# A group's coefficients and up row numbers: made ahead of the next group's first dot, or behind it

**Profile.** The page is one execution under the profiler, slowest core; times in us unless marked ns, Lnnn a source line. Parts: engine busy times, 40 slices in busy tenths (PEclk is TensorE's granted clock), DMA queues, the critical chain, the costliest instruction groups (busy, mean ns, idle before and its releaser), DMA issues.

```text
span 831.3 us, 5768 instructions; the slowest of 8 cores (818.0 to 831.3 us)
## 1 busy us (share of the span) xinstructions
PE 567.2 (68%) x2328; PEld 194.1 (23%) x2328; DVE 230.6 (28%) x409; ACT 61.9 (7%) x155; POOL 127.9 (15%) x132
## 2 busy tenths in 40 slices
PE   2876686998876676676666775676754556777566
PEld 0321241443421121121111221222211112222122
DVE  1000010120000000000010000036838677799855
ACT  0200010021000000010000000101001110111100
POOL 0000000000000000000000000001425466477521
PEclk9899999999899999999899999999896779899668
DMA  8999999999999999999999999999999999999984
GB/s 271 345 341 340 343 345 341 343 342 341 339 342 344 345 346 343 348 350 345 339 344 346 348 342 347 349 346 327 347 341 335 327 336 324 335 327 292 334 313 138
DMA packets 33450, 276.23 MB, mean 332 GB/s; under 512 B 11779, under 2 KB 12035, under 8 KB 12299
## 3 DMA queue, kind: packets, MB, share of 16 engines
q1 hardware_dynamic: 14992, 207.63, 72.5%
q0 software_dynamic: 18432, 68.24, 24.5%
HBM read 341.32 MB, written 0.52 MB: 411 GB/s over the span
## 4 chain that ended last, share of the span: by engine, by line
DMA 77%; PE 14%; issue 5%; DVE 2%; POOL 1%; SPq 0%; ACT 0%; POOLq 0%; DVEq 0%
DMA slot_pair<-stream 59%; DMA slot_pair<-up,up_rows 9%; PE bank L391 8%; DMA slot_pair<-down,expert 5%; DMA home_keys<-down,expert 4%; PE bank L466 3%; PE bank L652 3%; DVE products_b L1048 1%; POOL slot_pair L374 1%; PE h_rows L641 0%; SPq L323 0%; DVE x L1073 0%; DVE gate L1072 0%; DVE dots L1048 0%; PE h_rows L583 0%
## 5 line engine op out<-in xcount | busy, mean ns | idle before, releaser
L391 PE MATMUL bank<-slot_pair,cond_rep 128*64 128x512 f32 x768 | 200.3, 668 | 109.5 <-DMA slot_pair<-stream 109.5
L652 PE MATMUL bank<-slot_pair,diag 128*64 128x512 f32 x480 | 125.8, 683 | 73.6 <-DMA slot_pair<-up,up_rows 73.6
L391 PE MATMUL bank<-slot_pair,h_t 128*64 128x512 f32 x448 | 111.8, 648 | 40.2 <-DMA slot_pair<-stream 39.0
L391 PEld LDWEIGHTS bank<-slot_pair,cond_rep 128*64 128x64 f32 x768 | 57.3, 152 | 245.8 <-issue 123.6
L360 POOL DMA_INDIRECT home_xr<-down,expert x6 | 6.1, 1012 | 574.4 <-DVE expert L1022 572.4
L652 PEld LDWEIGHTS bank<-slot_pair,diag 128*64 128x64 f32 x480 | 42.7, 157 | 155.9 <-issue 150.2
L374 POOL DMA_INDIRECT slot_pair<-up,up_rows x64 | 63.3, 989 | 87.4 <-PE bank L652 51.8
L391 PEld LDWEIGHTS bank<-slot_pair,h_t 128*64 128x64 f32 x448 | 33.5, 146 | 113.5 <-issue 69.3
L831 DVE TENSOR_TENSOR small<-h_rows,vec 128x8 f32<-128x8 f32 x8 | 1.0, 165 | 168.3 <-PE h_rows L410 168.3
L391 PE MATMUL bank<-slot_pair,m_t 128*64 128x512 f32 x128 | 34.2, 682 | 16.0 <-DMA slot_pair<-stream 15.9
L924 DVE TENSOR_TENSOR gate<-gate,bank 128x512 f32<-128x512 f32 x2 | 1.4, 688 | 96.7 <-PE bank L391 96.7
(11 more groups left out here) (179 smaller groups left out, 353.7 us busy)
## 6 DMA issues: line engine op xcount, KB each, us to landing
slot_pair<-stream SPq DMA_DIRECT2D x97, 2048.0 KB, 32.6
xr<-x_rows SPq DMA_DIRECT2D x1, 1024.0 KB, 14.2
pool_wt<-pool_w SPq DMA_DIRECT2D x1, 1024.0 KB, 34.1
keys<-keys_t SPq DMA_DIRECT2D x1, 1024.0 KB, 33.7
slot_pair<-up,up_rows POOLq DMA_INDIRECT x64, 18.9
vec<-vec_in SPq DMA_DIRECT2D x1, 488.5 KB, 4.4
slot_pair<-down,expert POOLq DMA_INDIRECT x22, 23.9
out<-x SPq DMA_DIRECT2D x1, 256.0 KB, 2.1
```

Of the source, the lines that this page charges most:

```text
L391: mm = pe.matmul(bank[b][h * T:(h + 1) * T, :], lhs(cc), w[:, c, h, :], start=(cc == 0 and not opened), stop=(cc == 2 * count - 1))
L652: mm = pe.matmul(bank[g][h * T:(h + 1) * T, :], lhs, rows[:, h * BANK:(h + 1) * BANK], start=first, stop=last)
```

**Starting point.**

| | before |
|---|---|
| median time (3 runs) | 832.84 us |
| the profiled execution's own time | 833.08 us |
| its span (slowest core) | 831.3 us |
| spans of the cores | 818.0 to 831.3 us |
| PE / DVE / ACT / POOL busy | 567.2 / 230.6 / 61.9 / 127.9 us |
| moved by DMA | 276.23 MB, 332 GB/s in the mean |
| of this by the gathers' queue | 18432 packets, 68.24 MB |
| chain that ended last | DMA 77%, PE 14%, issue 5%, DVE 2% |

**Computes.**

```python
def peer_ffn(h, w_query, sub_keys, expert_down, expert_up):
    ...                                   # product keys: idx, gate (n_tok, 8, 16)
    def block(args):
        hb, ib, gb = args
        u = expert_down[ib]
        a = jnp.einsum('td,thkd->thk', hb, u)
        act = jax.nn.gelu(a, approximate=False) * gb
        vv = expert_up[ib]
        return jnp.einsum('thk,thkd->td', act, vv)
```

**Patch.** The call of `weighted(k)` moves from behind the last dot of group k to behind the first dot of group k+1. That of the last group stays behind the last dot. Nothing else is touched: operations, gathers, their order and all waits are the same.

```diff
@@ -1047,8 +1047,9 @@
                     dve.tensor_tensor_reduce(products[n % 2][:, :], down_row[s][:, :], h2_rows[:, :], 1.0, 0.0,
                                              ALU.mult, ALU.add, accum_out=dots[:, n:n + 1]).then_inc(dots_done, 1)
-                    if n % PER == PER - 1:
-                        weighted(n // PER)
+                    if n >= PER and n % PER == 0:
+                        weighted(n // PER - 1)
+                weighted(PICK_GROUPS - 1)
```

**Outcome.** Change in run time: +0.27%.

| | before | changed |
|---|---|---|
| median time | 834.38 us (21 runs, 832.5 to 837.0) | 836.40 us (21 runs, 834.3 to 839.0) |
| ratio | | 1.0027, 95% interval 1.0018 to 1.0036 |
| profiled execution, own time | 833.08 us | 837.51 us |
| its span, slowest core | 831.3 us (core 1) | 835.7 us (core 2) |
| span of core 2 | 829.5 us | 835.7 us |

The account below looks back on a forecast made before the run. It took the DMA transfers to set the time nearly everywhere, except a gap near 750 us and the tail. Plus 3 us, plus half a microsecond in the tail, minus about 1 us gave 2.4 us: 835.2 us, between 831.8 and 839.0.

Parts of the forecast that it names:

- VectorE saves 0.27 us a group, but only where it waits for no row: VectorE's wait for the gelu goes, paying only in some five groups around the gap near 750 us: at most 1.5 us.
- the sum: Plus 3 us and half a microsecond in the tail, minus about 1 us saved on VectorE: 2.4 us, 835.2 us.
- GpSimd's first late up gather moves from 714.64 to about 720 us, the next to 730, and it stays some 3 us late: Up gathers on GpSimd: first 5.4 us later, that at 727.02 to about 730, then 3 us late as TensorE waits shrink.
- The first sum: When the first late up gather's numbers come: about 716.23 + 2.29 + 0.85 = 719.4 us, so it starts near 720.
- Around the gap near 750 us the idle time of the DMA engines grows by up to 3 us: At the gap, about 1.8 us idle before, the queue can't hide GpSimd's lateness: up to 3 us more idle time.
- Up to 720 us the queue is deep enough to hide the delay: Before the gap near 750 us, enough rows are queued up to 720 us to hide GpSimd's later gathers.
- The tail costs 0 to 1 us: Gathers at 792.22 go out near 799, with rows still queued until about 805: 0 to 1 us.
- The way to the other side: Queue hides the delay throughout, down buffers come free sooner, the gap shrinks: about 831.5 us; faster by over 0.2%: chance 0.15.

**Why the prediction was right in direction and size, and where a step missed.**

Main cause of the outcome: GpSimd waits longer for a group's up row numbers before it gathers, and so do the down gathers that stand behind. The numbers come a dot later, and where VectorE waits for that dot's down row, later by that wait as well. The transfers then run dry. With GpSimd alone made to wait for the next group's first dot, and VectorE and ScalarE left as before, the kernel took 0.29% longer (0.17 to 0.40%), against 0.27% (0.18 to 0.36%) for the change. The loss arises in groups 7 to 12 of the 16: with these alone made late it was 0.45% (0.28 to 0.62%), with those ahead or behind alone nothing that can be told from zero.

- *VectorE saves 0.27 us a group, but only where it waits for no row.* The idle time ahead of the coefficients is gone in the trace, and the time is longer all the same. The saving of about 1 us in the sum was never measured by itself. The kernel where only GpSimd waits lacks it and takes the same time within the interval, so it isn't seen, and intervals of about 1 us to either side couldn't show it.
- *GpSimd's first late up gather moves from 714.64 to about 720 us, the next to 730, and it stays some 3 us late.* They came at 717.81 and 727.88. The first sum took over the moment at which the down row landed before (716.23 us); it landed by 714.04 now. So only 0.9 us of lateness were left at the second. Then it grew on this core: the first up gathers of later groups, 758.14 and 768.22 us before, start at 764.98 and 775.05, 6.8 us later. The prediction had GpSimd's waits for TensorE shrink; here two gathers between wait 3.35 and 3.08 us for an up buffer, where the longest such wait before was at most 1.16 us. What holds these buffers longer wasn't traced. In the mean of the 8 cores the lateness in groups 8 to 12 is 1.0 to 2.4 us, so the 3 us are too much for the mean and too little for the worst core.
- *Around the gap near 750 us the idle time of the DMA engines grows by up to 3 us.* On the core that is slowest after the change it grew from 2.3 to 5.3 us between 740 and 770 us. In the mean of the cores it grew by 0.4 us there, and by 2.1 us from 600 to 800 us. With groups 8 to 12 alone late the kernel took 0.30% longer (0.12 to 0.47%), so a loss in these groups is real.
- *Up to 720 us the queue is deep enough to hide the delay.* This step failed. With group 7 alone late, the group whose numbers were ready at 711.3 us before (core 1), the kernel took 0.41% longer (0.24 to 0.57%); in its trace GpSimd waited 10.3 us on core 2 before it gathered on, and the DMA engines' share fell to 0.59 from 730 to 740 us. On the same chip with this group in time the wait was 3.9 us and the share 0.94. It holds for the groups before: with groups 0 to 6 alone late the time was the same (ratio 0.9990 to 1.0016). The sum came out nearly right, 2.4 for 2.25 us, although the hole ahead of 740 us was missing from it, and that is luck: the delays seem not to add. Each part alone, 0.41 and 0.30%, costs about as much as the whole change, 0.27%; the two would add up to 0.71%. Groups 7 to 12 together cost 0.45% (0.28 to 0.62%), which the intervals don't separate from 0.71%; the whole change's 0.18 to 0.36% they do, though across two chips. That GpSimd, once late, is no longer held by numbers that come late fits the traces, but wasn't tried by itself.
- *The tail costs 0 to 1 us.* At most 0.3 us: with groups 13 and 14 alone late the ratio was 0.9990 (0.9976 to 1.0004), -0.8 us. The half microsecond that the sum had for it isn't seen. The three terms of the sum (3 + 0.5 - 1) make 2.5 us, where 2.4 stands; nothing hangs on it.
- *The way to the other side: the queue hides the delay throughout and buffers come free sooner.* It holds for the early groups alone, and perhaps for the tail.

GpSimd's pace tells where a delay can be made up. A gather takes 0.99 us of it and at least 1.26 to 1.29 us pass from one start to the next, so the 8 gathers of a group take 10.1 to 10.3 us, as long as VectorE's work for a group (about 10 us). On core 1 before, the 8 gathers from 714.64 to 727.02 us took 12.4 us, of which 2.3 us were waits. They took up most of the first delay, 3.2 us, and left 0.9. The 40 gathers from 727.02 to 778.30 us took 51.3 us, where 50.4 is the least, so next to nothing could be taken up there. The Trainium skill, page "DMA: Bandwidth & Descriptors", section "SWDGE vs HWDGE vs iDMA", says that for DMAs issued from GpSimd a core of that engine computes the descriptors in software. The trace agrees so far that each gather keeps GpSimd busy, for 0.99 us.

**What to carry to other kernels.**

Ahead of moving work behind a longer operation, ask who waits for its result: here VectorE won 0.27 us a group, and the numbers for the engine that issues the transfers came a dot later, 2.3 us, or more. An order that hides a short wait puts the result behind the next item's own wait for data, so its price is that wait too, 4.5 us in one group. Look for the stretches where the issuing engine works without a pause: there it has no waits of its own that could take up a delay. The same delay in the groups ahead of them cost nothing here (0.9990 to 1.0016).

**What the runs showed that was not expected.**

- Delays in different groups seem not to add: 0.41% for one group, 0.30% for the five behind it, 0.45% for all six, 0.27% for all fifteen that the change makes late. They were measured on two chips, and the intervals are wide.
- Idle DMA time is a rough measure of the loss. In the mean of the 8 cores, from 600 to 800 us, it grows by 2.1 us beside 2.25 us of time, but also by 1.2 us with groups 0 to 6 late and by 0.9 us with groups 13 and 14 late, which cost nothing. A single core can lose 5.1 us in the middle and end 0.4 us later, as its tail had 4.4 us of idle time to give.
- The releaser that the profile names can be the wrong one: with group 7 alone late the gather at 732.93 us is put down to TensorE, but it starts 0.79 us behind the end of `up_rows` (731.97 + 0.17), the same distance as elsewhere (0.78 and 0.79 us).
- Two chips run the kernel before at 834.5 and 851.0 us, 2.0% apart. No edit ran on both, so whether the ratios carry over isn't shown.
